# The gate matrix of an expert layer: one comparison of 1024 numbers for both one-hot tiles, gates multiplied in by ScalarE and VectorE

### What is the reference?

```python
def peer_ffn(h, w_pq, sub_keys, expert_down, expert_up):
    ...
    experts = jnp.take_along_axis(cand_i.reshape(T, PEER_HEADS, PEER_TOPK * PEER_TOPK), best_pos, axis=-1)
    gate = jax.nn.softmax(best_s, axis=-1)
    u = expert_down[experts]
    act = jax.nn.gelu(jnp.einsum('td,thkd->thk', t, u, preferred_element_type=jnp.float32), approximate=False)
    wgt = (gate * act).astype(t.dtype)
    vv = expert_up[experts]
    return jnp.einsum('thk,thkd->td', wgt, vv)
```

### What was edited?

VectorE compares the column numbers with i1 and i2 of four tokens in one instruction of 2 x 4 x 128 numbers per partition. The gates are multiplied in afterwards, in place: row 0 by VectorE, after it has done `into_a`, rows 1 to 3 by ScalarE. TensorE's matmuls of the group wait for all four rows. The fourth row's Abs and Relu, and the tile of negated gates with the instruction that fills it, are gone.

```diff
-    hot1 = pb("e_hot1", [P, HOTS, GROUP, NE])
-    hot2 = pb("e_hot2", [P, HOTS, GROUP, NE])
+    hot = pb("e_hot", [P, HOTS, 2, GROUP, NE])
...
                 def gates(g):
 
-                    pe.wait_ge(S["hot1_ready"], g + 1)
-                    pe.wait_ge(S["hot2_ready"], g + 1)
-                    pe.wait_ge(S["hot1_act"], g + 1)
+                    pe.wait_ge(S["hot_dve"], g + 1)
+                    pe.wait_ge(S["hot_act"], (GROUP - 1) * (g + 1))
...
-                def gated_last(g):
-
-                    k = GROUP - 1
-                    t = g * GROUP + k
-                    if g >= HOTS:
-                        act.wait_ge(S["w_mm"], g - HOTS + 1)
-                    row = hot1[:, g % HOTS, k, :]
-                    nc.scalar.activation(row, iota[:, :], ACT.Abs, bias=i1T[:, t:t + 1], scale=-1.0).then_inc(S["dist_ready"], 1)
-                    act.wait_ge(S["dist_ready"], g + 1)
-                    nc.scalar.activation(row, row, ACT.Relu, bias=gT[:, t:t + 1], scale=ngT[:, g:g + 1]).then_inc(S["hot1_act"], 1)
+                def gate_rows(g):
+
+                    act.wait_ge(S["hot_ready"], g + 1)
+                    for k in range(1, GROUP):
+                        t = g * GROUP + k
+                        row = hot[:, g % HOTS, 0, k, :]
+                        nc.scalar.activation(row, row, ACT.Copy, scale=gT[:, t:t + 1]).then_inc(S["hot_act"], 1)
...
-                gated_last(0)
-                gated_last(1)
+                gate_rows(0)
+                gate_rows(1)
                 for g in range(GROUPS):
                     if g + 2 < GROUPS:
-                        gated_last(g + 2)
+                        gate_rows(g + 2)
                     to_a(g)
...
-                def gated(g):
+                def compared(g):
 
                     if g >= HOTS:
                         dve.wait_ge(S["w_mm"], g - HOTS + 1)
-                    for k in range(GROUP - 1):
-                        t = g * GROUP + k
-                        ins = V.tensor_scalar(hot1[:, g % HOTS, k, :], iota[:, :], i1T[:, t:t + 1], gT[:, t:t + 1], ALU.is_equal, ALU.mult)
-                    ins.then_inc(S["hot1_ready"], 1)
                     tokens = slice(g * GROUP, (g + 1) * GROUP)
-                    V.tensor_tensor(hot2[:, g % HOTS, :, :], iota[:, :].rearrange("p (a n) -> p a n", a=1).to_broadcast([P, GROUP, NE]),
-                                    i2T[:, tokens].rearrange("p (a n) -> p a n", n=1).to_broadcast([P, GROUP, NE]),
-                                    ALU.is_equal).then_inc(S["hot2_ready"], 1)
+                    V.tensor_tensor(hot[:, g % HOTS, :, :, :], iota[:, :].rearrange("p (a k n) -> p a k n", a=1, k=1).to_broadcast([P, 2, GROUP, NE]),
+                                    iT[:, :, tokens].rearrange("p a (k n) -> p a k n", n=1).to_broadcast([P, 2, GROUP, NE]),
+                                    ALU.is_equal).then_inc(S["hot_ready"], 1)
+
+                def gate_first(g):
+
+                    dve.wait_ge(S["hot_ready"], g + 1)
+                    row = hot[:, g % HOTS, 0, 0, :]
+                    V.tensor_scalar(row, row, gT[:, g * GROUP:g * GROUP + 1], None, ALU.mult).then_inc(S["hot_dve"], 1)
...
                 for g in range(GROUPS):
-                    gated(g)
+                    compared(g)
                     if g >= 2:
                         into_a(g - 2)
+                    gate_first(g)
```

More of the change, by code:

```diff
@@ L1844, in peer @@
     B = pb("e_b", [P, STAGED, T])
-    i1T, i2T, gT = (pb("e_" + n, [P, T]) for n in ("i1T", "i2T", "gT"))
-    ngT = pb("e_ngT", [P, GROUPS])
+    iT, gT = pb("e_iT", [P, 2, T]), pb("e_gT", [P, T])
+    pb.at[0] += 4 * GROUPS
     iota = pb("e_iota", [P, P])
     hot_at = pb.at[0]
-    hot1 = pb("e_hot1", [P, HOTS, GROUP, NE])
-    hot2 = pb("e_hot2", [P, HOTS, GROUP, NE])
+    hot = pb("e_hot", [P, HOTS, 2, GROUP, NE])
     assert pb.at[0] == env["peer_at"]
@@ L1894, in peer @@
         names = """in_const in_keys diag_ready hv_ready h_lo_ready norm_mm lo_pool lo_dve unit_done psd_read score_mm sc_copied
-            dve_step t_sub t_exp iv_ready picks_mm picks_copied hot1_ready hot2_ready hot1_act dist_ready neg_ready w_mm w_read_dve w_read_act
+            dve_step t_sub t_exp iv_ready picks_mm picks_copied hot_ready hot_dve hot_act w_mm w_read_dve w_read_act
             staged_mult weighted g_hi_ready g_lo_ready gate_mm gate_ready prod_done x_done out_x in_crow in_ada ada_done""".split()
@@ L1999, in gates @@
                     for k in range(GROUP):
-                        last = nc.tensor.matmul(ps[:, 4 + g % 4, k * NE:(k + 1) * NE], hot2[:, g % HOTS, k, :], hot1[:, g % HOTS, k, :],
+                        last = nc.tensor.matmul(ps[:, 4 + g % 4, k * NE:(k + 1) * NE], hot[:, g % HOTS, 1, k, :], hot[:, g % HOTS, 0, k, :],
                                                 start=True, stop=True)
@@ L2136, in _ @@
                 act.wait_ge(S["picks_copied"], 3)
-                nc.scalar.activation(ngT[:, :], gT[:, :].rearrange("p (g k) -> p g k", k=GROUP)[:, :, GROUP - 1], ACT.Copy, scale=-1.0).then_inc(S["neg_ready"], 1)
-                act.wait_ge(S["neg_ready"], 1)
-                gated_last(0)
-                gated_last(1)
+                gate_rows(0)
+                gate_rows(1)
                 for g in range(GROUPS):
                     if g + 2 < GROUPS:
-                        gated_last(g + 2)
+                        gate_rows(g + 2)
                     to_a(g)
@@ L2299, in _ @@
                 V.tensor_tensor(e, e, esum[:, :].rearrange("p (a c) -> p a c", c=1).to_broadcast([P, 16, 16]), ALU.mult).then_inc(S["iv_ready"], 1)
-                for i, dst in enumerate((i1T, i2T, gT)):
+                for i, dst in enumerate((iT[:, 0, :], iT[:, 1, :], gT[:, :])):
                     dve.wait_ge(S["picks_mm"], i + 1)
-                    V.tensor_copy(dst[:, :], ps[:, 4 + i, 0:T]).then_inc(S["picks_copied"], 1)
+                    V.tensor_copy(dst, ps[:, 4 + i, 0:T]).then_inc(S["picks_copied"], 1)
                 dve.wait_ge(S["picks_copied"], 3)
```

### What did one profiled run look like?

One profiled execution on the slowest core, in us unless ns is written; L12 is line 12 of the kernel. 1 busy time (PEld: TensorE's weight loads), 2 busy tenths in 40 slices (PEclk: granted clock), 3 DMA queues, 4 the chain that ended last, 5 costly groups with the idle time before them and its releaser, 6 DMA issues. The chain is left out here.

```text
span 3157.9 us, 48895 instructions
## 1 busy us (share of the span) xinstructions
PE 2945.2 (93%) x19366; PEld 2694.8 (85%) x19366; DVE 2303.7 (73%) x4101; ACT 1484.3 (47%) x2301; POOL 427.0 (14%) x250
## 2 busy tenths in 40 slices
PE   6899998999999898999899999998799879999998
PEld 5798887888888787999789988887699879988887
DVE  4858996686899766793976677777599496556665
ACT  3354433434433344445654455554454574445554
POOL 0100000010000000697000000001189500000000
PEclk8999999999999999999999999999899999999999
DMA  6435554543455452555136677773245414555554
GB/s 196 162 127 187 201 200 148 191 172 130 177 200 200 165 183 86 172 183 174 41 141 233 221 246 246 272 269 125 101 162 183 133 46 161 185 180 193 193 193 160
DMA packets 125974, 547.95 MB, mean 174 GB/s; under 512 B 13715, under 2 KB 17972, under 8 KB 101300
## 3 DMA queue, kind: packets, MB, share of 16 engines
q1 hardware_dynamic: 125604, 544.30, 50.2%
q10 hardware_dynamic: 144, 0.52, 0.0%
HBM read 538.48 MB, written 6.29 MB: 173 GB/s over the span
## 5 line engine op out<-in xcount | busy, mean ns | idle before, releaser
L1979 PE MATMUL e_ps<-k_hhi,q_hi 128*128 128x256 f32 x2304 | 657.4, 285 | 0.1
L1979 PE MATMUL e_ps<-k_hlo,q_hi 128*128 128x256 f32 x2304 | 653.1, 283 | 0.0
L1979 PE MATMUL e_ps<-k_hhi,q_lo 128*128 128x256 f32 x2304 | 653.0, 283 | 0.0
L2259 DVE TENSOR_TENSOR q_lo<-q_raw,q_hi 128x1024 fp32r<-128x1024 f32 x394 | 483.0, 1226 | 184.1 <-ACT q_hi L2068 183.1
L2068 ACT ACTIVATE q_hi<-q_raw 128x1024 fp32r<-128x1024 f32 x538 | 564.8, 1050 | 4.0 <-DMA q_raw<-up 2.8
L739 DVE TENSOR_TENSOR k_wlo<-k_raw,k_whi 128x2048 fp32r<-128x2048 f32 x158 | 361.1, 2289 | 149.2 <-ACT k_whi L565 149.1
L1979 PEld LDWEIGHTS e_ps<-k_hhi,q_hi 128*128 128x128 f32 x2304 | 444.0, 193 | 0.6 <-DVE k_hlo L2286 0.5
L1979 PEld LDWEIGHTS e_ps<-k_hlo,q_hi 128*128 128x128 f32 x2304 | 443.8, 193 | 0.0
L1979 PEld LDWEIGHTS e_ps<-k_hhi,q_lo 128*128 128x128 f32 x2304 | 443.3, 192 | 0.0
L565 ACT ACTIVATE k_whi<-k_raw 128x2048 fp32r<-128x2048 f32 x158 | 301.3, 1912 | 240.5 <-PE f_psA L423 93.2
L1960 POOL TENSOR_TENSOR q_lo<-q_raw,q_hi 128x1024 fp32r<-128x1024 f32 x144 | 370.8, 2588 | 79.4 <-ACT q_hi L2068 79.0
(11 more groups left out here) (351 smaller groups left out, 5398.2 us busy)
## 6 DMA issues: line engine op xcount, KB each, us to landing
k_raw<-ws SPq DMA_DIRECT2D x180, 1024.0 KB, 4.8
q_raw<-down SPq DMA_DIRECT2D x288, 512.0 KB, 3.5
q_raw<-up SPq DMA_DIRECT2D x256, 512.0 KB, 3.6
k_x<-ada SPq DMA_DIRECT2D x48, 512.0 KB, 3.7
e_ada<-ada SPq DMA_DIRECT2D x48, 512.0 KB, 5.2
out<-k_x SPq DMA_DIRECT2D x3, 1024.0 KB, 4.3
k_x<-out SPq DMA_DIRECT2D x3, 1024.0 KB, 6.9
k_x<-x SPq DMA_DIRECT2D x2, 1024.0 KB, 5.9
```

The source lines that it names most:

```text
L1979: last = nc.tensor.matmul(psD(n), w, h, start=kt == 0 and i == 0, stop=kt == KT - 1 and i == 2)
L2259: V.tensor_tensor(lo[:, i % RING, :], raw[:, i % RING, :], hi[:, i % RING, :].bitcast(F32), ALU.subtract).then_inc(S["lo_dve"], 1)
```

### How long did it take before?

| | before |
|---|---|
| median of 3 runs | 3161.75 us (3154.93 to 3165.53) |
| profiled execution, its time | 3160.13 us |
| its span | 3157.9 us |
| TensorE matmul busy | 2945.2 us (93%) |
| VectorE busy | 2303.7 us (73%) |
| ScalarE busy | 1484.3 us (47%) |
| gate matrices of the second layer, 2491.00 to 2618.30 us | VectorE busy 123.01, ScalarE 89.08, TensorE 98.52 of 127.30 us |
| gate matrices of the first layer, 1489.00 to 1618.00 us | VectorE busy 122.42, ScalarE 88.20, TensorE 101.59 of 129.00 us |

### Faster or slower?

Run time went up by 0.9%.

| | before | changed |
|---|---|---|
| median | 3163.64 us (4 runs, 3154.93 to 3167.47) | 3189.35 us (4 runs, 3187.86 to 3190.17) |
| ratio to before | | 1.009, 95% interval 1.0072 to 1.0108 |
| span of the profiled execution | 3157.9 us | 3188.0 us |
| VectorE's new comparison, one | | 1221 ns (pitch 1.14 us) |

The account below looks back on a forecast made before the run. The prediction took VectorE to bound the gate stage, busy for 123 of 127 us. Waits of 24 us behind down units less 4 us of VectorE work gave +20 us: 3181 us, range 3164 to 3192.

Parts of the forecast that it names:

- VectorE saves next to nothing: Gate stage: a group costs VectorE 1.64 us instead of 1.67, giving back 0.03 us x 128 groups, about 4 us.
- TensorE starts later against VectorE, by some 1.1 us: Gate stage: three ScalarE rows (0.3 + 0.3 + 0.4 us) and a 0.24 us hand-over make TensorE run some 1.1 us later.
- ScalarE's fourth row was ready early before: Gate stage before the change: the fourth row was ready early, so TensorE began a group right behind VectorE's comparison.
- It is waited out behind the down units: Behind each 2.9 us down unit, into_a's wait grows from 0.17 to about 1.3 us; elsewhere two groups of slack hide it.
- The sum of the waits, 24 us: Gate stage: some 1.1 us lost in each of 11 down units, in two layers, 24 us.
- The count, 22 places: Gate stage: the later start is lost in each of 11 down units, in two layers, some 1.1 us each.

### Why was the prediction right in its direction and too small in its size?

The prediction was 3181 us (3164 to 3192), slower by over 0.3% with a chance of 0.75. The kernel took 3189.35 us, 25.7 us or 0.9% more than before. Point by point:

- VectorE saves next to nothing. Right: one comparison of 1024 numbers takes 1.14 us from start to start, where three gated rows and a comparison of 512 took 1.37, and the row that VectorE gates afterwards takes back 0.20 of these 0.23. Over both layers VectorE is 6.2 us less busy (4 were forecast); 1.5 of these are the first gated rows of each layer, which are slow in both kernels.
- TensorE starts later against VectorE, by some 1.1 us. Right: three rows of ScalarE now stand between the comparison and the matmuls, which start 1.13 us behind the comparison instead of 0.15. The reason given, that ScalarE's fourth row was ready early before, was not so in ten groups of the second layer, one behind each unit: there TensorE waited for that row, 13.8 us in all, and started 1.37 us behind the comparison. VectorE didn't wait for those groups, and the sum doesn't rest on them. That the later start is the main cause was shown in both directions. With the new instructions kept and only TensorE's wait for the gated rows taken away (the gates are then left out of the result), the kernel took 3162.99 us (1.0009 of before, no difference that can be told). With VectorE's old instructions and three rows of ScalarE put into the chain, it took 3196.82 us (1.0114).
- It is waited out behind the down units, about 1.3 us in each, and is hidden elsewhere. Right in place: `into_a` trails by two groups, a unit of 2.9 us uses that up, and behind no other group did VectorE wait over 0.3 us, but for the last ones of a layer (1.58 us, and 1.38 and 1.53 before). With the same instructions, but each unit cut in two halves a group apart, the kernel took 3162.42 us.
- The sum of the waits, 24 us (1.1 us behind each of 11 units in two layers). This is the step that failed, by its size: between the two kernels VectorE's idle time in the two stages rose from 9.9 to 48.6 us, by 38.7. The prediction priced each wait with TensorE's matmuls at full clock and put the clock at nothing. Only 6 of the 20 waits were so (1.25 us); 14 were 2.7 to 3.2 us, because TensorE's granted clock had fallen ahead of the unit: in one case a group took 2.04 instead of 1.13 us and the unit 3.44 instead of 2.87. The waits behind units grew from 8.3 to 47.0 us. Of these 38.7 us, 20 x (1.25 - 0.17) = 21.6 us are the later start, and the other 17 are the clock. With idle TensorE kept busy by matmuls whose results are not used, the clock rose from 0.88 to 0.99 in the second layer, the waits were 1.3 us in 19 of 20 places, and the kernel took 3170.75 us, 18.6 us less (15.5 if each is taken against the kernel before that ran beside it). The trace of the kernel before already had the price: 5 of its 20 waits were 0.94 to 1.65 us instead of 0.17.
- The count, 22 places. There were 20, since the eleventh unit of a layer stands behind the last group and holds up no `into_a`. This made the term larger by some 2 us, against the miss.

So the main cause of the 0.9% is the later start of TensorE behind ScalarE's three rows, in a stage where VectorE sets the pace and has no slack behind a down unit; a clock that fell from 2.4 to 1.2 GHz for part of the time made it larger by four fifths (17 us on 21.6). The sum is then +38.7 of waits, -6.2 of work, -2 elsewhere, 30 us in the profiled executions.

In the second layer TensorE idled 28.8 us ahead of the groups' matmuls before the change, and 35.5 us after it. These are the lines of the kernel before and of the changed one, where the last part gives the idle time and what ended it:

```profile
L2000 PE MATMUL e_ps<-e_hot,e_hot 128*128 128x128 f32 x512 | 70.0, 290 | 28.8 <-DVE e_hot L2245 15.0 <-ACT e_hot L2105 13.8
L1998 PE MATMUL e_ps<-e_hot 128*128 128x128 f32 x512 | 75.8, 305 | 35.5 <-DVE e_hot L2242 31.0 <-issue 3.9 <-ACT e_hot L2100 0.5
```

That filled gaps keep the clock up is shown by the run with unused matmuls. The sum of the idle time alone doesn't tell how low the clock will be: without the wait for the rows TensorE idled 25.3 us there, less than before the change, and its clock was 0.91 instead of 0.96.

The Trainium skill (TensorE: Matmul & The Clock Gate, section "A second HAM failure mode: psum-queue depth-cycling") tells of a kernel in which TensorE, cycling through the banks of PSUM, idled shortly but often between groups of matmuls, and its clock went back and forth between the two levels. The traces here agree, though the gaps come from another cause: with gaps of 0.5 to 1.5 us between the groups the granted clock was 0.79 over one unit and 1.00 over the next, and with the gaps filled it was 0.97 and 0.99 over the stretches.

What stays open: why the kernel with the new instructions and without the wait was no faster than before, with VectorE 6 us less busy. Slow matmuls made the wait long behind 10 units where they did so behind 5 before, and the waits behind the units came to 18.5 us against 8.3, which is more than the 6 us saved; but what made the clock fall more often was not tried. Nor was a fourth set of one-hot tiles, with `into_a` a group further behind.

### What carries over to other kernels?

Where one engine sets the pace, moving work off it can lose more than it gives, if the work comes back between that engine's output and the next engine's input. So count, beside each engine's busy time, how far the consumer trails the producer and what the longest block is that stands between: here TensorE's start 1.37 us behind the comparison cost VectorE nothing in ten groups that had no unit right behind them, and its start 1.13 us behind it cost about 1.1 us each time that a unit of 2.9 us stood between. And where TensorE has idle gaps, look at all instances of a wait in the trace, not at one: if some are long because the clock was low (5 of 20 here), price the change with those too, not at the full clock alone.

### What was not expected of the hardware?

- A kernel with 14 to 16 us more of busy TensorE per layer, 240 matmuls by the profile's count, was 18.6 us faster, since the clock stayed up (0.99 instead of 0.88 in the second layer).
- The clock falls in a pattern: in the second layer of the changed kernel the waits behind ten units were 1.25, 2.74, 2.72, 2.73, 2.70, 1.25, 1.26, 3.20, 2.79 and 2.79 us, and in the first layer the same within 0.07 us. The short ones stand behind the first unit, behind the one that follows five groups instead of six, and behind the next.
- The first short row of a layer took 2.25 us instead of 0.28 on VectorE, as the first gated rows did before (3.00 us for three instead of 0.85); it lies ahead of all this and is the same in both kernels but for 0.75 us.
